# Input projection of an encoder trunk: five column groups in ten chunks in place of eight equal chunks

## The edit

The projection has five column groups with bounds 0, 512, 896, 1280, 1792, 2144. Each group has two chunks, the upper and the lower 512 rows of its columns, and two steps: the first multiplies both chunks with the first 128 tokens, the second with the other 128. The evictions move one step behind the product. VectorE's comes ahead of all else in its step. The splits run three chunks ahead in every step. In the first layer group 0 goes to two banks of `bank_acc`, and its first products start pair by pair of row blocks. Later steps move by two, and slots of the rings count through both layers.

```diff
-IN_N = 8
-IN_C = IN_W // IN_N
+IN_AT = [AQ, BQ, (BQ + CQ) // 2, CQ, DCQ, IN_W]
+IN_G = len(IN_AT) - 1
+IN_N = 2 * IN_G
...
-WMAX = KD * IN_C
+WMAX = 2048
...
-SCORES, SOFTMAX, TURN, VALUES, HEAD_OUT = 8, 9, 10, 11, 12
+SCORES, SOFTMAX, TURN, VALUES, HEAD_OUT = 10, 11, 12, 13, 14
...
 SPLIT_AT = [[s + AHEAD] for s in range(STEPS)]
-SPLIT_AT[0:IN_N + 1] = [[]] + [[s + 2] for s in range(1, IN_N - 1)] + [[IN_N + 1, IN_N + 2], [IN_N + AHEAD]]
...
+        def in_bank(g, t, l):
+            return (bank_w[:, t, :] if l or g else bank_acc[:, 2 + t, :])[:, 0:in_width(g)]
+        def slot(c, l):
+            return (l * NC + c) % RING
...
+                elif kind == "in":
+                    k = KD // 2 * (i % 2) + 2 * h
+                    src = w_in.rearrange("l (k p) n -> l p k n", p=P)[l, :, k:k + 2, IN_AT[i // 2]:IN_AT[i // 2 + 1]]
+                    sp.dma_start(dst.rearrange("p (k n) -> p k n", k=2), src).then_inc(done, 16)
...
 # ScalarE
+            def in_evac(g, l):
+                act.wait_ge(in_half, l * IN_G + (g + 1))
+                nc.scalar.activation(qkv[:, 0, IN_AT[g]:IN_AT[g + 1]], in_bank(g, 0, l), ACT.Copy).then_inc(in_act, 1)
...
-                    if kind == "in" and j:
-                        in_evac(j, l)
+                    if kind == "in" and j % 2:
+                        in_evac(j // 2, l)
...
 # VectorE
                 for s in range(STEPS):
                     kind, j = CHUNKS[s]
+                    if 0 < s <= IN_N and s % 2 == 0:
+                        dve.wait_ge(w_used, used_count(l, s - 1))
+                        nc.vector.tensor_copy(qkv[:, 1, IN_AT[s // 2 - 1]:IN_AT[s // 2]],
+                                              in_bank(s // 2 - 1, 1, l)).then_inc(in_dve, 1)
                     if s == 2:
                         a_squares(l)
...
-                    if kind == "in":
-                        dve.wait_ge(w_used, used_count(l, j))
-                        nc.vector.tensor_copy(qkv[:, 1, j * IN_C:(j + 1) * IN_C],
-                                              bank_w[:, in_bank(j, 1, l), 0:IN_C]).then_inc(in_dve, 1)
...
 # TensorE
+            def project_part(g, t, l, half, ks=range(KD // 2), lo_counts=None):
+                c, tok = 2 * g + half, slice(t * P, (t + 1) * P)
+                hi, lo = k_view(w_hi, c, KD // 2, l), k_view(w_lo, c, KD // 2, l)
+                kcs = [half * KD // 2 + k for k in ks]
+                sides = [(act_hi[:, kc, tok], act_lo[:, kc, tok], hi[:, k, :], lo[:, k, :]) for k, kc in zip(ks, kcs)]
+                ins = split_product(in_bank(g, t, l), sides, kcs[0] == 0, kcs[-1] == KD - 1, lo_counts)
+                if t == T - 1 and ks[-1] == KD // 2 - 1:
+                    ins.then_inc(w_used, 1)
+                elif kcs[-1] == KD - 1:
+                    ins.then_inc(in_half, 1)
...
-            def project_both(j, l):
-                pe.wait_ge(w_lo_ready, lo_count(l, j))
-                pe.wait_ge(in_act, l * IN_N + j)
-                if j == 2:
-                    pe.wait_ge(in_dve, l * IN_N + 1)
-                project(j, 0, l)
-                pe.wait_ge(in_dve, l * IN_N + j)
-                project(j, 1, l)
+            def project(g, t, l):
+                if l or g > 1:
+                    pe.wait_ge((in_act, in_dve)[t], l * IN_G + g)
+                for half in range(2):
+                    if t == 0:
+                        pe.wait_ge(w_lo_ready, lo_count(l, 2 * g + half))
+                    project_part(g, t, l, half)
...
                     if kind == "in":
-                        project_both(j, l)
+                        project(j // 2, j % 2, l)
```

## What the kernel has to compute

```python
IN_SPLITS = (256, 128, 128,  256, 256, 256,  256, 128, 128,  192, 128, 32)   # a: q k v, b: q k v, c: q k v, d: q kv rope
IN_W = sum(IN_SPLITS)                                                        # 2144
for l in range(DEPTH):                                                       # 2
    h = rms_norm(x, norm1_g[l])
    aq, ak, av, bq, bk, bv, cq, ck, cv, c_q, c_kv, k_rope = split(h @ w_in[l], cuts)
    aq, ak = axial_rope(rms_norm(aq)), axial_rope(rms_norm(ak))
    ...                                                  # the four mixers o_a, o_b, o_c, o_d
    y = einsum('bsnc,ncd->bsnd', stack(o_a, o_b, o_c, o_d), w_branch[l])
    g = sigmoid(h @ w_gate[l] + b_gate[l])
    x = x + sum(g * y, axis=2) @ w_o[l]
    x = x + square(relu(rms_norm(x) @ w_ff1[l])) @ w_ff2[l]
```

## Baseline

| | |
|---|---|
| time, median of 3 runs (lowest to highest) | 823.09 us (822.76 to 823.43) |
| the profiled execution's own time, and its span | 823.43 us, 821.6 us |
| TensorE matmul busy | 809.4 us, 99% of the span |
| VectorE busy | 565.8 us, 69% |
| ScalarE busy | 427.6 us, 52% |
| GpSimd busy | 55.9 us, 7% |
| mean share of the DMA queue that loads the weights | 52.0% of 16 engines |
| share of TensorE, of VectorE in the chain that ended last | 94%, 3% |
| granted TensorE clock | 0.998 of full speed |

### Profiler output for the unedited kernel

One profiled execution on the slowest core, in us unless ns is written; L12 is line 12 of the kernel. 1 busy time (PEld: TensorE's weight loads), 2 busy tenths in 40 slices (PEclk: granted clock), 3 DMA queues, 4 the chain that ended last, 5 costly groups with the idle time before them and its releaser, 6 DMA issues.

```text
span 821.6 us, 12232 instructions
## 1 busy us (share of the span) xinstructions
PE 809.4 (99%) x4451; PEld 680.6 (83%) x4451; DVE 565.8 (69%) x827; ACT 427.6 (52%) x722; POOL 55.9 (7%) x97
## 2 busy tenths in 40 slices
PE   7999999999999999999999999999999999999996
PEld 7997767877898888888899877677778988888885
DVE  6667767867676766666767677688775676666773
ACT  6455765664354444433564476558544554433442
POOL 2430000000010000000013100000000100000000
PEclk9999999999999999999999999999999999999999
DMA  8976653554357555666556757345344575666541
GB/s 278 228 235 203 182 180 105 143 175 161 110 158 231 171 181 181 202 204 203 173 154 194 243 170 209 101 152 162 109 158 147 182 226 183 204 204 192 179 140 51
DMA packets 85658, 145.12 MB, mean 177 GB/s; under 512 B 5036, under 2 KB 54448, under 8 KB 85616
## 3 DMA queue, kind: packets, MB, share of 16 engines
q1 hardware_dynamic: 82912, 137.12, 52.0%
q0 software_dynamic: 2496, 7.36, 3.4%
q10 hardware_dynamic: 208, 0.08, 0.0%
HBM read 143.49 MB, written 1.05 MB: 176 GB/s over the span
## 4 chain that ended last, share of the span: by engine, by line
PE 94%; DVE 3%; ACT 1%; POOL 1%; DMA 0%; issue 0%; POOLq 0%; ACTq 0%
PE bank_w L1300 14%; PE bank_w L1302 13%; PE bank_w L1301 13%; PE bank_acc L1300 8%; PE bank_acc L1301 8%; PE bank_acc L1302 8%; PE bank_w L1595 5%; PE bank_ox L1595 5%; PE bank_w L1597 3%; PE bank_ox L1597 3%; PE bank_acc L1396 2%; PE bank_ox L1426 2%; PE bank_acc L1409 2%; DVE w_lo L876 2%; DMA cst<-in_table 0%; PE bank_ox L1302 0%
## 5 line engine op out<-in xcount | busy, mean ns | idle before, releaser
L876 DVE TENSOR_TENSOR w_lo<-raw,w_hi 128x1024 fp32r<-128x1024 f32 (+1 forms) x256 | 307.6, 1243 | 56.2 <-ACT w_hi L614 55.8
L614 ACT ACTIVATE w_hi<-raw 128x1024 fp32r<-128x1024 f32 (+1 forms) x256 | 259.5, 1061 | 35.7 <-DMA raw<-in_w_gate 11.9
L1300 PE MATMUL bank_w<-w_hi,act_both 128*128 128x268 f32 (+1 forms) x512 | 178.1, 348 | 0.7 <-DVE act_both L903 0.6
L1302 PE MATMUL bank_w<-w_hi,act_both 128*128 128x268 f32 (+1 forms) x512 | 173.9, 340 | 0.0
L1301 PE MATMUL bank_w<-w_lo,act_both 128*128 128x268 f32 (+1 forms) x512 | 173.7, 339 | 0.0
L1300 PEld LDWEIGHTS bank_w<-w_hi,act_both 128*128 128x128 f32 x512 | 96.2, 188 | 16.8 <-issue 6.0
L1302 PEld LDWEIGHTS bank_w<-w_hi,act_both 128*128 128x128 f32 x512 | 96.2, 188 | 11.1
L1301 PEld LDWEIGHTS bank_w<-w_lo,act_both 128*128 128x128 f32 x512 | 96.3, 188 | 10.2 <-issue 0.5
L1300 PE MATMUL bank_acc<-w_hi,part_hi 128*128 128x512 f32 x256 | 100.2, 391 | 0.0
L1301 PE MATMUL bank_acc<-w_lo,part_hi 128*128 128x512 f32 x256 | 100.1, 391 | 0.0
L1302 PE MATMUL bank_acc<-w_hi,part_lo 128*128 128x512 f32 x256 | 99.9, 390 | 0.0
(11 more groups left out here) (197 smaller groups left out, 1173.8 us busy)
## 6 DMA issues: line engine op xcount, KB each, us to landing
raw<-in_w_ff SPq DMA_DIRECT2D x128, 512.0 KB, 4.6
raw<-in_w_gate SPq DMA_DIRECT2D x64, 512.0 KB, 4.7
raw<-in_w_in SPq DMA_DIRECT2D x32, 536.0 KB, 5.5
raw<-in_w_o SPq DMA_DIRECT2D x16, 512.0 KB, 4.6
gate_row<-in_b_gate POOLq DMA_DIRECT2D x16, 256.0 KB, 4.4
raw<-in_w_branch SPq DMA_DIRECT2D x16, 256.0 KB, 4.5
raw<-in_w_branch SPq DMA_DIRECT2D x8, 512.0 KB, 4.5
xs<-in_x SPq DMA_DIRECT2D x2, 512.0 KB, 4.2
```

The costliest lines, as they stand in the source:

```text
L614: nc.scalar.activation(half_view(w_hi, c, h), raw_half(c, h), ACT.Copy).then_inc(w_hi_ready, 1)
L876: nc.vector.tensor_tensor(half_view(w_lo, c, hf), raw_half(c, hf), f32(half_view(w_hi, c, hf)), ALU.subtract).then_inc(w_lo_ready, 1)
L1300: nc.tensor.matmul(dst, s_hi, m_hi, start=first, stop=False)
L1302: ins = nc.tensor.matmul(dst, s_lo, m_hi, start=False, stop=last)
```

## Timing with the edit

The kernel now needs 0.91% more time.

The changed kernel takes 831.97 us as the median of 7 runs (826.8 to 833.2), the kernel before 823.09 us in the same session. The ratio of the two means is 1.0091, with a 95% interval of 1.0065 to 1.0117. It is slower, and its runs differ by 6.4 us where those of before differ by 0.7 us. The profiled execution took 827.75 us, so it is one of the shorter ones.

What follows compares the result with a forecast made beforehand. The prediction took TensorE to bound the kernel where the change acts. From 823.1 us it subtracted 1.6 us for wider products and added 0.8 us of waits, giving 822.3 us, with a range from 820.0 to 825.4 us.

Steps and rivals of the forecast that it cites:

- The bound and the gain: Projection: TensorE bounds it; fewer, wider products take 46.6 us instead of 47.4 us, gaining 0.8 us per layer.
- The wait of 0.4 us in each layer: VectorE's eviction of group 1 in step 4: the split ahead of it waits for a weight load; 0.8 us in all.
- The strongest way to the other side: Projection: loads set the order, splits come 1 to 2 us later, TensorE waits some 4 us; 825.5 us, chance 0.24.

## Afterwards

### Why the prediction was wrong

**The main cause.** TensorE waited 6.4 us for evictions that stood, in program order, behind splits whose weights landed late and behind the norm of mixer a. The side work that hangs on step and chunk numbers had stayed where it was, while the steps under it became shorter (48 products of 268 columns took 5.93 us; a step of 24 products takes 4.2 us with 384 columns and 5.5 us with 512). The norm and rotation of mixer a kept steps 3 and 4, and GpSimd's loads kept the chunks 3 to 7 that they wait for. So they fell into the stretch in which the weights of chunks 5 and 6 were wanted, and GpSimd's loads went beside these: a half of chunk 6 took 11.72 us to land. With the norm two steps later and GpSimd's loads two to three chunks later, nothing left out, the changed kernel took 820.28 us instead of 831.97 us, and in its profiled execution all new waits of TensorE were gone. The spans of the profiled executions, 826.0 and 817.0 us, differ by 9.0 us, of which 6.4 us are waits and 1.7 us the low clock after one of them; 0.9 us are open.

What is not shown is why the kernel before bore the same collision. From 25 to 35 us its DMA engines were busy 0.87 of the time at 192 GB/s, less than the 222 GB/s of the changed kernel, ScalarE waited 2.05 us for a half of chunk 5, and TensorE waited for nothing. The change also moved the splits of the projection from two chunks ahead to three, so that an eviction stands behind the split of a later chunk. No run kept the two chunks or evicted ahead of the splits, so this may be a part of the cause and another cure.

**The bound and the gain.** I said that TensorE bounds this stretch and that wider products save 0.8 us in each layer. The first holds for the kernel before and for the changed one once its waits are gone, the second was too small. The single products cost what I took for them (0.229 us for 512 columns, 0.17 us for 384, 0.16 us for 352). Without the waits the kernel is 2.7 us faster than before with all work in it, and 4.2 us with the norm later and the projection's loads from chunk 2 on halved. In that last kernel the first layer took from its first product to the transposes of mixer b 58.60 - 11.50 = 47.1 us, before 59.95 - 11.59 = 48.4 us: 1.3 us. The second layer's stretch gains 1.6 us. The remaining 1.3 us of the 4.2 us (1.9 us by the spans of the profiled executions, 821.6 and 816.8 us) I cannot explain by any row.

**The wait of 0.4 us in each layer.** This is the step that failed. I set 12.6 us that TensorE gives VectorE against some 10 us of its work, and took 0.4 us for the rest without a sum of its own. The profile shows 3.4 us in the first layer and 3.0 us in the second, and 2.8 us of these are waits for ScalarE, for which I had no term at all. Three things were missing in it:

- The load. I took 5.5 us, the median of before; the load that counted took 11.72 us. GpSimd's table and first bias run went out at 21.5 and 24.8 us, between the weights. With the bias runs and latent weights out of the way the second half of chunk 5 was still split only at 31.1 us; with the table and the three small loads behind it out of the way too, both halves were there before 26.6 us. The Trainium skill, page "DMA: Bandwidth & Descriptors", section "Issuing engines are not separate DMA queues", says that transfers started by ScalarE, SyncE or GpSimd run on the same 16 DMA engines and interleave. The trace agrees: from 25 to 35 us the DMA engines were busy 0.96 of the time at 222 GB/s in the changed kernel, and 0.87 at 288 GB/s with GpSimd's loads moved.
- GpSimd's root. I counted 10 us on VectorE between two evictions and left out the wait for the inverse root that the norm needs. With half of each load the weights came in time, and VectorE waited 2.48 us for it; from the start of one eviction to the end of the next it took 12.3 us, and 4.9 us of waits stayed. In the changed kernel the late load hid this wait: the root was done at 31.77 us and the norm began at 33.03 us, behind a split.
- GpSimd's addition of the bias. It ran from 43.8 to 50.2 us beside four splits of VectorE, which took 6.19 us; with GpSimd's small loads later, and so its addition too, the same four took 3.96 us. In the first layer this brought no wait; in the second the four took 6.96 us and TensorE waited 0.5 us behind them. The Trainium skill, page "SBUF — State Buffer", section "Who interferes with whom", says that a VectorE instruction with two inputs in SBUF contends with a GpSimd instruction that reads SBUF. The trace agrees: with two sets of banks an addition of VectorE that takes 0.96 us otherwise took 4.87 us beside GpSimd's.

**The clock.** The sum had no term for it. After a wait of 1.8 us that ended at 32.55 us, the granted clock was 0.59 from 32 to 36 us, so mostly at the lower level of 1.2 GHz. That costs 1.7 us. The four other new waits, of 0.5 to 1.6 us, were followed by a clock of 1.00. In the executions of 832 to 833 us the mean granted clock was 0.992 to 0.994, in the profiled one of 827.75 us 0.995, and before the change 0.998. So the clock is a part of the spread; how much of the rest are longer waits stays open, as the trace is of the one of 827.75 us.

**The strongest way to the other side.** I had named it: the loads set the order, TensorE waits for VectorE in steps 3 and 5, some 4 us, 825.5 us. Its mechanism is what happened: TensorE waited for VectorE in step 5 of both layers and step 7 of the second, 3.6 us, though not in step 3, and for ScalarE in step 4 of both layers, 2.8 us. I gave it a chance of 0.24 because I priced loads by their median, and its time lacked ScalarE's part and the clock.

**The rivals.** A second set of banks, which lets each group be evicted one group later, moved the waits from the evictions to the splits (833.68 us). One chunk per step with these banks brought 828.62 us. The norm moved alone gave 829.23 us, GpSimd's bias runs and latent weights moved alone 825.58 us, and these two moves together 822.94 us, with 3.3 us of waits: the table and the small loads behind it had to move as well.

### What to carry to other kernels

When steps become shorter or are counted anew, look for all that hangs on their numbers: waits on chunk counts in other engines' programs, and side work placed "in step 3". A load's price is that of its own stretch, with all other loads that now fall into it; a median over the kernel hides it. And where TensorE was never idle, a new wait can cost more than itself: one of the five here, of 1.8 us, was followed by 1.7 us of loss at the lower clock, the others were not.

### What I had not expected of the hardware

- A load of 512 KB of weights, which takes 4.7 us to land where the gates are computed, took 11.72 us in a stretch in which the DMA engines were busy 0.96 of the time.
- A table of 480 KB with three small loads of 66 KB in all behind it, issued by GpSimd from 21.5 us on, held a half of chunk 5 back by about 5 us: with the norm, the bias runs and the latent weights already later it was split at 31.1 us, and with these four loads later too before 26.6 us. The four were moved together, so the share of the table is not known. While they were still in their old place, from 26 to 29 us, the DMA engines were busy 0.88 of the time at only 100 GB/s, though no bias run had been issued yet; the changed kernel has 1.02 and 93 GB/s from 27 to 29 us.
- A VectorE addition took five times its time (4.87 against 0.96 us) beside additions of GpSimd. The kernel before has it too: two splits that take 2.46 us took 6.20 us beside GpSimd's addition in the second layer, and no wait of TensorE came of it.
- With two sets of banks, after a wait of 6.5 us, TensorE had a granted clock of 0.56 from 50 to 55 us. The stretches (us; busy time of TensorE, its weight loads, VectorE, ScalarE and GpSimd, each with its count of instructions; granted clock; DMA share; GB/s):

```profile
43.00:50.00 7.00, 0.71 (x4) 0.25 (x2) 7.00 (x3) 1.58 (x2) 4.01 (x5) 0.83 0.15 50
50.00:55.00 5.00, 4.82 (x13) 3.81 (x14) 3.09 (x6) 1.58 (x2) 0.00 (x0) 0.56 0.89 258
55.00:60.00 5.00, 5.00 (x23) 4.12 (x22) 1.86 (x2) 2.61 (x3) 0.00 (x0) 1.00 0.85 308
```
